# Padding the sparse scores and index products of a streaming encoder step to 128 rows

### Which function is being tuned?

```python
def dsa_attend(k, v, k_idx, pos_k, rel_bias, n_top, q, q_idx, w_idx, pos_q):
    dots = einsum('bthd,bsd->bths', q_idx, k_idx) * (IDX_DIM ** -0.5)      # 8 index heads of 64
    score = einsum('bths,bth->bts', relu(dots), w_idx)
    score = where(chunk_admissible(pos_q, pos_k), score, -inf)
    _, sel = top_k(score, n_top)                                          # 256 keys for each query
    ...
    logits = einsum('btkgd,btjkd->btkgj', qg, k_sel) * (B_HEAD_DIM ** -0.5) + bias   # 2 groups of 4 heads, 64 wide
    p = softmax(where(valid, logits, -inf))
    o = einsum('btkgj,btjkd->btkgd', p, v_sel)

def mla_attend(ckv, kpe, pos_k, q_lat, q_pe, pos_q):
    s = einsum('bthc,bsc->bhts', q_lat, ckv) + einsum('bthr,bsr->bhts', q_pe, kpe)
    ...
```

### What does the change do?

`qbT` and `qiT` get 8 slots of 128 columns instead of 4. In `qbT` the slots of group 0 hold queries in partitions 0 to 63 and zeros below, those of group 1 the other way round; in `qiT` the even and the odd heads in the same way. The zeros are written once in the setup, and each tile's copy writes only the live halves, so one copy becomes two of 64 partitions. L966 and L884 then multiply all 128 rows, without a tile position. S uses the third slot of the ring in place of `qbTs`. To make room, `ident_f`, which only the setup reads, becomes a view of `mix`. The planner's costs of the two copies go up. The index products of S (L893) take the new slot, but stay in their 64x32 parts.

```diff
-    ident_f = sb("ident_f", [128, 128], F32)
+    ident_f = mix[:, 0:256].bitcast(F32)
...
-    qbT_r = [sb("qbT%d" % j, [128, 4, 128], BF16) for j in range(3)]
-    qbTs = sb("qbTs", [128, 8, 128], BF16)
+    qbT_r = [sb("qbT%d" % j, [128, 8, 128], BF16) for j in range(3)]
...
-    qiT = sb("qiT", [128, 4, 128], BF16)
+    qiT = sb("qiT", [128, 8, 128], BF16)
...
-                 "qp": {"DVE": 0.75}, "qb": {"ACT": 0.6}, "qi": {"DVE": 0.6}, "oT": {"ACT": 1.1}, "uv": {"DVE": 0.75}, "mT": {"ACT": 1.1},
+                 "qp": {"DVE": 0.75}, "qb": {"ACT": 1.15}, "qi": {"DVE": 0.9}, "oT": {"ACT": 1.1}, "uv": {"DVE": 0.75}, "mT": {"ACT": 1.1},
...
-            e.matmul(out[:, 0:n], lhsT=qiT[r:r + 64, h // 2, :], rhs=KT[r:r + 64, 4 * c:4 * c + n // 128, 3, :], start=True,
-                     stop=True, tile_position=(r, 0)).then_inc(sig("pe_idx", "ps_idx", key), 1)
+            e.matmul(out[:, 0:n], lhsT=qiT[:, h, :], rhs=KT[:, 4 * c:4 * c + n // 128, 3, :], start=True,
+                     stop=True).then_inc(sig("pe_idx", "ps_idx", key), 1)
...
-            last = e.matmul(out[32 * b:32 * b + 32, 0:n], lhsT=qiT[r:r + 64, h // 2, 32 * b:32 * b + 32], rhs=rhs,
+            last = e.matmul(out[32 * b:32 * b + 32, 0:n], lhsT=qiT[r:r + 64, h, 32 * b:32 * b + 32], rhs=rhs,
...
-        r = 64 * g
-        last = e.matmul(sv, lhsT=KT[r:r + 64, f["blk"], 2, :], rhs=t["qbT"][r:r + 64, :, :], start=True, stop=not more, tile_position=(r, 0))
+        last = e.matmul(sv, lhsT=KT[:, f["blk"], 2, :], rhs=t["qbT"][:, 4 * g:4 * g + 4, :], start=True, stop=not more)
...
-        e.memset(qbTs[64:128, 0:4, :], 0.0)
-        e.memset(qbTs[0:64, 4:8, :], 0.0)
+        for j in range(3):
+            e.memset(qbT_r[j][64:128, 0:4, :], 0.0)
+            e.memset(qbT_r[j][0:64, 4:8, :], 0.0)
+        qz = qiT[:].rearrange("p (m t) q -> p m t q", t=2)
+        e.memset(qz[64:128, :, 0, :], 0.0)
+        e.memset(qz[0:64, :, 1, :], 0.0)
...
-            e.tensor_copy(out=qiT[:].rearrange("p a b -> p (a b)"), in_=w_bankb("qi", i)[:, 0:512]).then_inc(sig("dve_proj", "qiT", i), 1)
+            ve.wait_ge(*at("tpad"))
+            dst = qiT[:].rearrange("p (m t) q -> p m t q", t=2)
+            src = w_bankb("qi", i)[:, 0:512].rearrange("p (m q) -> p m q", m=4)
+            e.tensor_copy(out=dst[0:64, :, 0, :], in_=src[0:64])
+            e.tensor_copy(out=dst[64:128, :, 1, :], in_=src[64:128]).then_inc(sig("dve_proj", "qiT", i), 1)
...
-            if i >= 3:
+            ac.wait_ge(*at("tpad"))
+            if i == 2:
+                ac.wait_ge(*at("ps_s", unit_no[last_unit_of[(S, "s")]]))
+            elif i != S and i >= 3:
                 ac.wait_ge(*at("ps_s", unit_no[last_unit_of[(i - 3, "d")]]))
-            e.activation(out=t["qbT"].rearrange("p a b -> p (a b)"), in_=w_bankb("qb", i)[:, 0:512], func=AF.Copy).then_inc(sig("act_proj", "qbT", i), 1)
+            for g in range(2):
+                last = e.activation(out=t["qbT"][64 * g:64 * g + 64, 4 * g:4 * g + 4, :].rearrange("p a b -> p (a b)"),
+                                    in_=w_bankb("qb", i)[64 * g:64 * g + 64, 0:512], func=AF.Copy)
+            last.then_inc(sig("act_proj", "qbT", i), 1)
```

More of the change, by code:

```diff
@@ L202, in T @@
         if i == S:
-            return dict(sga=sga_r[1][:], sgb=sgb_r[1][:], sc=sc[:], mb=mb[:], qlatT=qlatT_r[1][:], qpeT=qpeT_r[1][:],
+            return dict(qbT=qbT_r[2][:], sga=sga_r[1][:], sgb=sgb_r[1][:], sc=sc[:], mb=mb[:], qlatT=qlatT_r[1][:], qpeT=qpeT_r[1][:],
                         cos=cos_s[:], sin=sin_s[:], o=o_s, r0=0, x=xs)
@@ L750, in pe_setup @@
                 h, jc = 2 * q + j // 2, j % 2
-                last = e.matmul(bank(q)[0:64, j * 128:(j + 1) * 128], lhsT=wq[jc][:, h * 96:h * 96 + 64], rhs=ident_f[:], start=True, stop=True)
+                last = e.matmul(bank(q)[0:64, j * 128:(j + 1) * 128], lhsT=wq[jc][:, h * 96:h * 96 + 64], rhs=ident_f, start=True, stop=True)
             last.then_inc(sig("pe_set", "ps_uqT", q), 1)
@@ L755, in pe_setup @@
                 h = 4 * q + j
-                last = e.matmul(bank(4 + q)[0:64, j * 128:(j + 1) * 128], lhsT=wq[q][:, 768 + j * 64:832 + j * 64], rhs=ident_f[:], start=True, stop=True)
+                last = e.matmul(bank(4 + q)[0:64, j * 128:(j + 1) * 128], lhsT=wq[q][:, 768 + j * 64:832 + j * 64], rhs=ident_f, start=True, stop=True)
             last.then_inc(sig("pe_set", "ps_ukT", q), 1)
@@ L939, in pe_qk @@
             e.matmul(sv[:, 0:256], lhsT=kp, rhs=t["qpeT"][:, :, q0:q0 + 32], start=False, stop=False, skip_group_check=True)
-            e.matmul(sv[:, 256:512], lhsT=kk, rhs=qbTs[:, :, q0:q0 + 32], start=False, stop=False, skip_group_check=True)
+            e.matmul(sv[:, 256:512], lhsT=kk, rhs=t["qbT"][:, :, q0:q0 + 32], start=False, stop=False, skip_group_check=True)
             last = e.matmul(sv[:, 256:512], lhsT=mb[:, kcol:kcol + nk], rhs=Rb[:, b, :].unsqueeze(1).to_broadcast([128, 2, 128]),
@@ L1656, in pool_setup @@
                         channel_multiplier=1).then_inc(sig("pool_set", "ident_b"), 1)
-        e.memset(ident_f[:], 1.0).then_inc(sig("pool_set", "ones_f"), 1)
+        e.memset(ident_f, 1.0).then_inc(sig("pool_set", "ones_f"), 1)
         po.wait_ge(*at("ones_f"))
-        e.affine_select(out=ident_f[:], in_=ident_f[:], pattern=[[-1, 128]], compare_op=ALU.is_equal, fill=0.0, base=0,
+        e.affine_select(out=ident_f, in_=ident_f, pattern=[[-1, 128]], compare_op=ALU.is_equal, fill=0.0, base=0,
                         channel_multiplier=1).then_inc(sig("pool_set", "ident_f"), 1)
```

6 lines of the change are left out of this document (removed).

### What did one profiled run look like?

One profiled execution on the slowest core, in us unless ns is written; L12 is line 12 of the kernel. 1 busy time (PEld: TensorE's weight loads), 2 busy tenths in 40 slices (PEclk: granted clock), 3 DMA queues, 4 the chain that ended last, 5 costly groups with the idle time before them and its releaser, 6 DMA issues.

```text
span 1462.0 us, 28958 instructions; the slowest of 8 cores (1445.2 to 1462.0 us)
## 1 busy us (share of the span) xinstructions
PE 1124.5 (77%) x7908; PEld 555.1 (38%) x7908; DVE 979.7 (67%) x2981; ACT 1027.7 (70%) x1952; POOL 193.2 (13%) x390
## 2 busy tenths in 40 slices
PE   3166510799899687787979888898889898998876
PEld 3032210577655332333333434343434343433332
DVE  2457677433357876768686888878787878877641
ACT  1045556555556665766868898898988989899874
POOL 2462110344310000000000000000000010000000
PEclk9576555899999776968777999899998999979799
DMA  8641200676321100101010101101010010100000
GB/s 227 230 157 57 69 1 0 197 232 203 103 70 53 51 30 22 51 1 51 2 50 1 51 16 37 43 9 47 9 44 6 10 45 1 49 1 16 1 15 15
DMA packets 61725, 83.17 MB, mean 57 GB/s; under 512 B 19200, under 2 KB 39424, under 8 KB 61568
## 3 DMA queue, kind: packets, MB, share of 16 engines
q1 hardware_dynamic: 61568, 81.33, 17.8%
HBM read 68.15 MB, written 13.09 MB: 56 GB/s over the span
## 4 chain that ended last, share of the span: by engine, by line
PE 55%; ACT 17%; issue 11%; DVE 9%; DMA 3%; SPq 2%; POOL 1%; DVEq 0%; ACTq 0%; POOLq 0%
PE psx L769 10%; ACT sb_mb L1625 7%; PE psx L968 6%; PE psx L966 6%; ACT sb_P L1633 4%; PE psx L884 4%; PE psx L863 4%; ACT sb_rr L1612 3%; PE psx L1020 3%; PE psx L955 3%; PE psx L1013 3%; PE psx L956 3%; DMA sb_cf<-w_in 2%; DVE sb_sc L1312 2%; PE psx L991 2%
## 5 line engine op out<-in xcount | busy, mean ns | idle before, releaser
L1633 ACT ACTIVATE sb_P<-psx 128x512 bf16<-128x512 f32 x676 | 411.6, 613 | 164.2 <-PE psx L941 58.0
L1625 ACT ACTIVATE sb_mb<-sb_sc,sb_bis 128x2464 bf16<-128x2464 f32 (+14 forms) x285 | 289.6, 1016 | 44.6 <-DVE sb_bis L1382 36.0
L1612 ACT ACTIVATE sb_rr<-psx,sb_wabs 128x512 f32<-128x512 f32 (+4 forms) x376 | 248.3, 666 | 54.9 <-PE psx L893 25.1
L1312 DVE SCALAR_TENSOR_TENSOR sb_sc<-sb_rr,sb_wsgn,sb_sc 128x512 f32<-128x512 f32 (+4 forms) x329 | 227.6, 692 | 42.1 <-ACT sb_rr L1612 34.7
L1368 DVE TENSOR_SCALAR_CACHE_REDUCE sb_mb<-sb_sc,sb_bis 128x1664 bf16<-128x1664 f32 (+14 forms) x285 | 227.2, 797 | 9.7 <-issue 0.2
L769 PE MATMUL psx<-sb_w_in_b,sb_hT 128*128 128x512 bf16 (+2 forms) x800 | 184.4, 380 | 17.5 <-ACT sb_hT L1529 6.2
L884 PE MATMUL psx<-sb_KT,sb_qiT 64*128 64x512 bf16 (+3 forms) x304 | 119.7, 399 | 41.6 <-ACT sb_rr L1612 34.7
L1671 POOL TENSOR_TENSOR sb_stt<-sb_stt,sb_cst 128x1 f32<-128x1 f32 (+1 forms) x51 | 31.7, 622 | 832.8 <-DVE sb_stt L1269 611.9
L1013 PE MATMUL psx<-sb_KA_ckv,sb_P 128*128 128x129 bf16 x1088 | 109.0, 225 | 29.1 <-ACT sb_P L1633 27.2
L966 PE MATMUL psx<-sb_qbT,sb_KT 64*128 64x512 bf16 x272 | 121.5, 447 | 11.3 <-DVE sb_mb L1390 10.5
L968 PE MATMUL psx<-sb_I,sb_mb 128*128 128x512 bf16 x266 | 120.5, 453 | 0.0
(11 more groups left out here) (231 smaller groups left out, 1828.5 us busy)
## 6 DMA issues: line engine op xcount, KB each, us to landing
sb_xb<-xp SPq DMA_DIRECT2D x32, 512.0 KB, 4.5
y_p<-sb_xb SPq DMA_DIRECT2D x16, 512.0 KB, 2.6
sb_sc<-w_in SPq DMA_DIRECT2D x12, 512.0 KB, 7.6
sb_cf<-c_kidx SPq DMA_DIRECT2D x32, 128.0 KB, 3.1
sb_cf<-c_ckv SPq DMA_DIRECT2D x16, 256.0 KB, 3.3
sb_cf<-c_k SPq DMA_DIRECT2D x16, 256.0 KB, 4.2
sb_cf<-c_v SPq DMA_DIRECT2D x16, 256.0 KB, 5.0
sb_sc<-c_ckv SPq DMA_DIRECT2D x16, 256.0 KB, 3.0
```

The lines of the kernel that those rows point to most:

```text
L1312: e.scalar_tensor_tensor(out=dst, in0=rr[no % 2][:, 0:n], scalar=wsgn[:, h:h + 1], in1=dst, op0=ALU.mult, op1=ALU.add).then_inc(sig("dve_i ...
L1612: e.activation(out=rr[no % 2][:, 0:n], in_=w_bank("dot", key)[:, 0:n], func=AF.Relu, scale=wabs[:, h:h + 1]).then_inc(sig("act_idx", "rr", ...
L1625: e.activation(out=t["mb"][:, nd:n], in_=t["sc"][:, nd:n], func=AF.Sign, scale=-1.0, bias=bis[:, 0:1], accum_out=bis[:, 4:5]).then_inc(sig ...
L1633: e.activation(out=Pt[no % 3][0:f["nk"], :], in_=bank(no % 2)[0:f["nk"], :], func=AF.Exp).then_inc(sig("act_att", "P", no), 1)
```

### How fast was the old version?

| | us |
|---|---|
| median of 3 timed runs | 1470.19 |
| fastest and slowest of them | 1466.81, 1487.87 |
| the profiled execution | 1463.61 |
| its span on the profiled core, 3, the slowest | 1462.0 |
| spans of cores 0 to 7 | 1452.4, 1449.2, 1450.3, 1462.0, 1452.3, 1445.2, 1457.1, 1449.2 |
| mean granted clock of cores 0 to 7 | 0.850, 0.851, 0.847, 0.840, 0.847, 0.854, 0.846, 0.850 |

### Faster or slower?

Faster: a run takes 3.2% less time than it did.

The changed kernel takes 1423.64 us (median of 4 runs, 1419.16 to 1447.02) against 1469.32 us for the kernel before, measured beside it. The ratio is 0.9684, with a 95% interval of 0.9638 to 0.9729. It is faster by 3.2%. A difference of 0.001 between two ratios is 1.5 us. The profiled executions have spans of 1462.0 us and 1417.6, so 44.4 us are to be found in the two traces.

A forecast was written before the change was run, and what follows sets the result against it. Bound mostly by PE in the tile loop (64-row switches, half-clock stretches), with ACT and the bisection next. -38 - 13 - 2 + 9 = -44 us from 1463.6 gave 1420 us, range 1375 to 1452.

The forecast's parts named there:

- setup and what leads to the second mask: Setup: DVE clears eight half tiles instead of two, six more at 0.48 us on the path, +3 us.
- (a): Tiles of 486 to 786 us: ACT's busy share rises from 201.4 of 300.3 us; -38 us, range -24 to -70.
- (b): Tiles of 786 to 1384 us: ACT's share rises from 0.896 towards 0.938; -13 us, range 0 to -27.
- (c): Last tile: 32 sparse attention units with nothing beside them lose their switches; -2 us, range 0 to -6.
- The 0.10 us each way: PE, going between 64-row and 128-row matmuls: about 0.10 us per direction at full clock, 0.20 for a 64-row matmul standing alone.
- The relief of the chain: L966, L968 and L884 hold 232 us of the tile loop's path; PE could give back 72 to 137 us.
- first rival: The clock stays as it is; only switches go, a third of 72 us, 24, reaches the time: 1447 us, chance 0.17.
- The bisection did not keep its pace: Rival: 19 dependent steps per tile keep their pace, masks come no sooner, PE waits longer: 1462 us, chance 0.12.
- ACT packed tightly: Rival: ACT reaches 0.87 in early tiles and 0.94 in late ones: 1380 us, chance 0.15.
- The projections did not fall to half clock: Slower rival: PE idles before masks, next tile's projections run at half clock, 55 us more: 1504 us, chance 0.05.
- The rule of packed pairs: Skill rule: half-height products packed in pairs are better; padding neighbouring index products loses 0.10 us each, 4 us of PE.
- What would show it: Tile-loop signs: gaps 0.22 us, half-clock sparse stretches at most some 5 us, clock above 0.93, ACT above 0.85, masks 54 to 60 us apart.

### Why was the prediction right, and where it was not?

**The total.** -44 us was the sum, and the two profiles differ by 44.4. This is partly luck: the terms were off and made up for each other.

| term | predicted | between the same masks |
|---|---|---|
| setup and what leads to the second mask | +3 | +9.6 |
| (a) five early tiles | -38 (-24 to -70) | -23.0 |
| (b) eight late tiles | -13 (0 to -27) | -30.1 |
| (c) last tile | -2 | -0.9 |
| copies and waits in the loop | +6 | in (a) and (b); none of it shows |

(The cuts of the prediction lay 22 to 34 us ahead of the masks, around the same number of tiles.)

**(a) was too large** because the step "at the 0.874 of the tile at full clock" asked too much of small tiles. They stayed at 0.757 of ACT. Their clock recovered in part, from 0.74 to 0.79 up to 0.84 to 0.94. Each interval became 3.8 to 5.0 us shorter, which is the prediction's own least, 4.9 us five times. The run with 17 steps shows what holds them: each step is worth 2.2 us there. The prediction had named this, as the reason to stay near the low end, and did not go far enough.

**(b) was too small**, and its end of -27 as well. The step that failed is "at the best tile's 0.938 it would be 571". ACT reached 0.942, which is the mechanism as predicted, but "I take the middle" had no ground. The three tiles in which ACT had been waiting for PE in stretches of solid half clock (1122, 1282 and 1358) give 18.6 of the 30.1 us. The other 11.5 come from tiles whose clock was 0.91 to 1.00 already. There the shorter distances are the likely source, which no run splits off.

**The setup.** The chain before and now at POOL's first copy behind the memsets:

```profile
67.06 1.63 POOL sb_KT L1711 x2
```

```profile
62.45 0.48 DVE sb_qbT L1139
...
66.23 0.48 DVE sb_qiT L1142
...
66.86 0.48 DVE sb_qiT L1143
...
72.91 1.63 POOL sb_KT L1717 x2
```

It starts 5.9 us later. The six added memsets follow one another every 0.63 us, 0.48 of work and 0.14 to start, so 3.8 us. The other 2.1 us stood there already ahead of the first memset, at 62.45 instead of 60.39; 1.0 of them is a load that the casts wait for and that ended later, at 54.33 instead of 53.30. The prediction had the work without the starts. At the first mask the lag is 7.0 us, at the second 9.6. Where the last 2.7 come from was not tried.

**The switch.** The 0.10 us each way were 0.10 in and 0.08 out in the median. That nothing but the switch makes the 0.32 is shown by the 65 rows, where L964 to L966 is 0.22 at full clock with only one row more.

**The relief of the chain**, 72 to 137 us, "won't all arrive": 125 us of the three products left the chain (232 to 107), and 44 arrived. The switch alone brought 15 of 49, near the third that the prediction gave it in its first rival.

**The clock.** "A solid row of matmuls half of which use 64 rows does not bring the clock back" was read correctly from the trace, but it was put down to the rows alone. That the stretches "begin where PE has waited for a mask" can hold for the first five only: ahead of 1121.27, 1281.02 and 1356.47 us PE had waited 0.55 to 0.73 us for an exponential. The runs show two causes that act together. With few rows alone the clock falls more often and comes back in some 3 us. With switches alone it stays up. With both it stays down for as long as the sparse units last, and the time is that of the kernel before. Padded rows of zeros count as rows here, as the run with 64-row small products shows beside the one with index products alone. The Trainium skill, "TensorE: Matmul & The Clock Gate", "What's actually happening", lets sustained activity of PE release the clock. The traces agree for 65 and for 128 rows without switches; if activity is read as the profile's busy time, they disagree for 24 us of solid PE at 0.50 and for the stretch at 0.53 above. That it is the drains of the switches, which the records don't show as idle time, that are missing from the activity is a guess that fits; no run here measures it.

**The rivals.** The clock did not stay as it was. The bisection did not keep its pace (59.7 us between the masks that were 64.6 apart), though it is what holds the early tiles now. ACT packed tightly in the late tiles only. The projections did not fall to half clock: the late tiles have 0.95 to 1.00. The rule of packed pairs: the neighbours of L883 that stand together now take 0.59 to 0.62 us for two at full clock, where they took 0.50: 0.10 more, as charged. A version packed in pairs was not tried, so what all of them would have brought stays open.

**What would show it** came true for the gaps (0.22), the stretches, the clock (0.95), and four of the five early mask intervals (51.6 to 59.7, where 54 to 60 was named), the late ones being longer. PE's wait for the mask hardly grew (9.5 and 5.0 us, 10.5 before), where it was expected to: PE's free time appeared as waits for exponentials instead. ACT's share, 0.854, met its mark of 0.85 by a hair.

### To carry over

When an engine is busy without a gap at half clock, look at what it does in that time: short switches and thin products together can hold it there, and removing either is worth more than its own length. A product over part of the rows that stands among full ones may cost more than the same product padded with zeros, if the columns stay the same. Price a relief by what waits for it: the same switches, 49 us of PE, were worth 15 us where PE had slack, and 41 us, with the clock that they then cost included, beside products of 65 rows.
